# A decoder step whose MLP multiplies by Strassen-Winograd blocks: the block products of the down projection in another order

### Which function is being tuned?

```python
def sq_relu_mlp(x, w_up, w_down):
    h = jax.nn.relu(x @ w_up)
    return (h * h) @ w_down

h = h + sq_relu_mlp(rmsnorm(h, p["norm_mlp"][layer]), p["w_up"][layer], p["w_down"][layer])
```

### What does the change do?

The order of a group becomes P2 for four units, then the chains of four (P1, P6, P7, P4) for units 0 and 1 and for 2 and 3, then the chains of two (P5, P3). VectorE's weight sums move from "four steps ahead of the product" to a table, `SUM_STEPS`; its refills and ScalarE's get tables for the first, the second and the later groups. In the first group T3 is made from the block B12 that is loaded into T1's room, so T3 has no load of its own there; B11 and piece 0 are loaded ahead of B21, and the second B11 and B22 only at steps 1 and 3. The twelve spare buffers and the operands' rooms are laid out anew, with three added waits on ring stores: SP before piece 11, ScalarE before the high part of piece 7, VectorE before the first S2 sums. In the up projection the weights of pair 1 lie each within one tile of h, and SP waits for T3's second tile once instead of for its first and its third. At the end, VectorE makes the low parts of six tiles at the last six steps, two more behind them, and only then adds up all squares; ScalarE makes two high parts, two squares, then the other highs, then the other squares, in three buffers instead of two.

```diff
-FIRST_X, LATER_X = ("B21", "B11", "T1", "T2"), ("T3", "T4", "B22")
-LAST_WEIGHT_AT = ("A11", "A12", "S2", "S1", "S3", "A22", "S4")
+FIRST_X, LATER_X = ("B21", "T2", "B11", "T1"), ("T3", "T4", "B22")
+LAST_WEIGHT_AT = ("A11", "S3", "A12", "A22", "S2", "S4", "S1")
...
-NORM_TILES = (0, 2, 1, 3, 4, 6, 5, 7)
+NORM_TILES = (1, 3, 0, 2, 5, 7, 4, 6)
...
-    for products_of in (("P5", "P3"), ("P1", "P6", "P7", "P4")):
+    for products_of in (("P1", "P6", "P7", "P4"), ("P5", "P3")):
...
+SUM_STEPS = {0: (("S3", 0), ("S3", 1)), 1: (("S2", 0),), 2: (("S2", 1),), 8: (("S3", 2), ("S3", 3)),
+             10: (("S2", 2), ("S2", 3)), **{s: tuple((x, u) for x in ("S1", "S4a", "S4")) for s, u in (
+                 (14, 0), (15, 1), (18, 2), (19, 3))}}
...
+FIRST_DVE = (("low", "B11", 0, 1), ("exact", "T4", 2, 3), ("low", "T2", 3, 4), ("low", "T3", 5, 6), ("low", "T4", 7, 8),
+             ("exact", "T1", 9, 11), ("low", "T1", 12, 13), ("low", "B22", 16, 17))
+SECOND_DVE = (("exact", "T3", -8, -7), ("exact", "T2", -6, -5), ("low", "B21", -4, -3), ("exact", "T4", -2, -1),
+              ("low", "B11", 0, 1), ("low", "T2", 2, 3), ("low", "T3", 4, 5), ("low", "T4", 6, 7), ("exact", "T1", 8, 9),
+              ("low", "T1", 11, 12), ("low", "B22", 13, 13))
+LATER_DVE = (("low", "B21", -12, -11), ("exact", "T3", -8, -7), ("exact", "T2", -6, -5), ("exact", "T4", -4, -3),
+             ("low", "B11", -2, -1), ("low", "T2", 1, 2), ("low", "T3", 3, 4), ("low", "T4", 5, 6),
+             ("exact", "T1", 7, 8), ("low", "T1", 9, 11), ("low", "B22", 12, 13))
+FIRST_ACT = (("T2", 0, 0), ("T3", 1, 2), ("T4", 4, 5), ("T1", 10, 12), ("B22", 8, 9))
+LATER_ACT = (("B21", -16, -15), ("B11", -8, -7), ("T3", -6, -5), ("T2", -4, -3), ("T4", 0, 1), ("T1", 9, 10),
+             ("B22", 11, 12))
...
+BEFORE_DVE = [(what, x, 0, half) for what, x in (("low", "B21"), ("exact", "T3"), ("exact", "T2")) for half in range(2)]
+BEFORE_ACT = [(x, 0, half) for x in ("B11", "B21") for half in range(2)]
...
-    (12, "B21"), (13, "T1"), (14, "T1b"), (18, "B22"), (21, "B11"), (23, "T2"), (25, "T3"), (27, "T4"))]
+        (6, "B21"), (14, "B11"), (16, "T2"), (17, "T3"), (19, "T4"), (25, "T1"), (26, "T1b"), (30, "B22"))])
...
-        for j, names in ((0, ("A11", "A12")), (2, ("A21", "A22"))):
+        sp.wait_ge(self.x_exact, self.at("x_exact", EXACT_X["T3", 1]))
+        for names in (("A11", "A12"), ("A21", "A22")):
             for x in names:
                 self.raw_used(sp, x, 0)
-            sp.wait_ge(self.x_exact, self.at("x_exact", EXACT_X["T3", j]))
...
+            if i == PAIRS - 1:
+                sp.wait_ge(self.up_done, self.at("up_done", PRODUCT["P1", i]))
+                self.load_operand(sp, "B11", 0)
+                self.load_piece(sp, 0)
             self.store(sp, "C21", i - 1)
...
+        self.load_h(sp, 2)
+        self.load_piece(sp, 8)
         sp.wait_ge(self.up_done, self.at("up_done", PRODUCT["P6", last]))
-        self.load_h(sp, 1)
-        self.load_piece(sp, 6)
+        self.load_operand(sp, "T2", 0)
         sp.wait_ge(self.up_done, self.at("up_done", PRODUCT["P5", last]))
-        for x in ("T1", "T1b"):
-            self.load_operand(sp, x, 0)
-        self.load_h(sp, 2)
-        self.load_piece(sp, 7)
...
+        self.load_operand(sp, "T1", 0)
+        for n in (9, 10):
+            self.load_piece(sp, n)
+        self.load_h(sp, 4)
+        sp.wait_ge(self.a_stored[0], self.ring_stored(0))
+        self.load_piece(sp, 11)
         self.store(sp, "C22", last)
...
         sp.wait_ge(self.up_done, self.at("up_done", PRODUCT["P4", last]))
-        self.load_h(sp, 4)
+        self.load_operand(sp, "T4", 0)
         self.store(sp, "C21", last)
+        for t in (6, 1, 3):
+            self.load_h(sp, t)
...
+            if n == 7:
+                act.wait_ge(self.a_stored[3], self.ring_stored(3))
...
+            elif x == "S2" and u < 2:
+                dve.wait_ge(self.a_stored[1 + u], self.ring_stored(1 + u))
...
-            if self.latent_next and n in (103, 104, 105, 107):
-                norm_tile(normed)
-                normed += 1
+            if self.latent_next and n >= len(DOWN) - 6:
+                norm_low(n - len(DOWN) + 6)
         if self.latent_next:
-            for i in range(normed, KD):
-                norm_tile(i)
+            for i in range(6, KD):
+                norm_low(i)
+            for i in range(KD):
+                norm_add(i)
```

More of the change, by code:

```diff
@@ L1400, in down_sums @@
[L1400 to L1413, removed]
+    return [(x, n // D_STEPS, u) for x, u in SUM_STEPS.get(n % D_STEPS, ())]
+FIRST_DVE = (("low", "B11", 0, 1), ("exact", "T4", 2, 3), ("low", "T2", 3, 4), ("low", "T3", 5, 6), ("low", "T4", 7, 8),
+             ("exact", "T1", 9, 11), ("low", "T1", 12, 13), ("low", "B22", 16, 17))
@@ L1415, in down_refills, with at_steps @@
+FIRST_ACT = (("T2", 0, 0), ("T3", 1, 2), ("T4", 4, 5), ("T1", 10, 12), ("B22", 8, 9))
+LATER_ACT = (("B21", -16, -15), ("B11", -8, -7), ("T3", -6, -5), ("T2", -4, -3), ("T4", 0, 1), ("T1", 9, 10),
+             ("B22", 11, 12))
+def at_steps(tables, first):
     out = []
     for g in range(D_GROUPS):
[L1417 to L1431, removed]
@@ L1432, in down_refills @@
-    return sorted(out, key=lambda x: x[0])
+        for *what, a, b in tables[min(g, len(tables) - 1)]:
+            out += [(g * D_STEPS + s, (*what, g, half)) for half, s in enumerate((a, b))]
+    return [(-1, x) for x in first] + sorted(out, key=lambda x: x[0])
 def of_step(table, n):
     return [x for at, x in table if at == n]
-D_DVE, D_ACT = down_refills("dve"), down_refills("act")
+BEFORE_DVE = [(what, x, 0, half) for what, x in (("low", "B21"), ("exact", "T3"), ("exact", "T2")) for half in range(2)]
@@ L1903, in act @@
             square("C11", i)
+            if i == PAIRS - 1:
+                for half in range(2):
+                    high_operand("B11", 0, half)
             if i + 1 < PAIRS:
@@ L1919, in act @@
         square("C21", last)
-        for half in range(2):
-            high_operand("T1", 0, half)
         square("C12", last)
@@ L1927, in act @@
                 high_piece(n + D_LEAD)
+            if self.latent_next and n in (len(DOWN) - 6, len(DOWN) - 5):
+                norm_high(n - len(DOWN) + 6)
         if self.latent_next:
-            for i in range(KD):
-                norm_tile(i)
+            for i in range(2):
+                norm_square(i)
+            for i in range(2, KD):
+                norm_high(i)
+            for i in range(2, KD):
+                norm_square(i)
     def pe(self, pe):
@@ L2220, in exact_operand @@
             at = {y: self.down_half(y, half) for y in ("B11", "T1", "T2", "T3", "T4")}
-            for y in {"T1": ("T1", "T1b"), "T2": ("B11",), "T3": ("T2", "T3"), "T4": ("T4",)}[x]:
-                dve.wait_ge(self.operand_in[OPERAND_LOADS[y][0]], self.at("operand_in", OPERAND_IN[y, g]))
+            needs = {"T1": ("T1", "T1b"), "T2": ("B11",), "T3": ("T2", "T3" if g else "T1"), "T4": ("T4",)}[x]
+            for y in needs:
+                dve.wait_ge(self.operand_in[OPERAND_LOADS[y][0]], self.operand_there(y, g))
             if x in ("T2", "T4"):
@@ L2287, in dve @@
         take("C21", last)
-        for half in range(2):
-            exact_operand("T1", 0, half)
+        for _, x, g, half in BEFORE_DVE[2:4]:
+            exact_operand(x, g, half)
         take("C12", last)
-        normed = 0
+        for _, x, g, half in BEFORE_DVE[4:]:
+            exact_operand(x, g, half)
         for n in range(len(DOWN)):
```

95 lines of the change are left out of this document (43 added, 52 removed).

### What does the profiler show before the change?

The page is one execution under the profiler, slowest core; times in us unless marked ns, Lnnn a source line. Parts: engine busy times, 40 slices in busy tenths (PEclk is TensorE's granted clock), DMA queues, the critical chain, the costliest instruction groups (busy, mean ns, idle before and its releaser), DMA issues. The chain is left out here.

```text
span 2891.2 us, 56353 instructions
## 1 busy us (share of the span) xinstructions
PE 2704.9 (94%) x23298; PEld 2554.2 (88%) x23298; DVE 1730.5 (60%) x2428; ACT 969.4 (34%) x1622; POOL 900.5 (31%) x629
## 2 busy tenths in 40 slices
PE   6999999989899999999798999899998999899998
PEld 5998988888799998999797989766798999889997
DVE  6566666656743448787646666355466434478784
ACT  3122222223433334333313444333234334333332
POOL 2100000013434336565431110012134434365552
PEclk9999999999999999999899999899999999999998
DMA  4112111122233367666111101377222332775652
GB/s 112 48 56 59 54 54 54 45 84 83 79 114 101 107 215 245 186 192 204 34 43 45 31 26 37 113 271 270 81 89 90 99 111 97 240 245 177 198 178 81
DMA packets 370461, 335.89 MB, mean 116 GB/s; under 512 B 29392, under 2 KB 305664, under 8 KB 368160
## 3 DMA queue, kind: packets, MB, share of 16 engines
q1 hardware_dynamic: 334848, 275.24, 30.2%
q0 software_dynamic: 4608, 41.95, 3.7%
q10 hardware_dynamic: 30752, 14.99, 2.0%
HBM read 272.55 MB, written 59.57 MB: 115 GB/s over the span
## 5 line engine op out<-in xcount | busy, mean ns | idle before, releaser
L1745 POOL TENSOR_TENSOR d_lo<-d_raw,d_hi 128x512 fp32r<-128x512 f32 x224 | 401.9, 1813 | 335.7 <-DVE d_raw L2258 198.1
L1808 ACT ACTIVATE d_hi<-d_raw 128x512 fp32r<-128x512 f32 x224 | 131.1, 620 | 298.5 <-DVE d_raw L2258 296.4
L1960 PE MATMUL G<-T_lo,d_hi 128*128 128x262 f32 x768 | 221.1, 288 | 10.0 <-issue 5.5
L1960 PE MATMUL G<-T_lo,wS_hi 128*128 128x262 f32 x768 | 220.2, 287 | 10.1 <-DVE T_lo L2097 10.1
L1737 POOL TENSOR_TENSOR wA_lo<-wA_raw,wA_hi 128x512 fp32r<-128x512 f32 x92 | 121.3, 1320 | 340.8 <-DVE wS_raw L2112 295.7
L1960 PE MATMUL G<-T_hi,d_lo 128*128 128x262 f32 x768 | 220.5, 287 | 0.0
L1960 PE MATMUL G<-T_hi,d_hi 128*128 128x262 f32 x768 | 220.5, 287 | 0.0
L1960 PE MATMUL G<-T_hi,wS_hi 128*128 128x262 f32 x768 | 219.3, 286 | 0.0
L1960 PE MATMUL G<-T_hi,wS_lo 128*128 128x262 f32 x768 | 219.2, 285 | 0.0
L233 PE MATMUL G<-h_x_lo,w_hi 128*128 128x350 f32 x768 | 178.6, 341 | 13.8 <-DVE h_x_lo L295 10.1
L1960 PE MATMUL G<-B_lo,d_hi 128*128 128x262 f32 x576 | 166.9, 290 | 22.2 <-DVE h L2268 11.2
(11 more groups left out here) (471 smaller groups left out, 8279.9 us busy)
## 6 DMA issues: line engine op xcount, KB each, us to landing
d_raw<-in_w_down SPq DMA_DIRECT2D x192, 256.0 KB, 4.6
kept_a<-ring SPq DMA_DIRECT2D x128, 262.0 KB, 3.0
T_raw<-kept_a SPq DMA_DIRECT2D x32, 1048.0 KB, 8.4
B_raw<-kept_a SPq DMA_DIRECT2D x24, 1048.0 KB, 6.8
wA_raw<-in_w_up SPq DMA_DIRECT2D x96, 256.0 KB, 3.3
d_spare<-in_w_down SPq DMA_DIRECT2D x64, 256.0 KB, 6.6
T_second<-kept_a SPq DMA_DIRECT2D x8, 1048.0 KB, 8.4
wS_raw<-in_w_up SPq DMA_DIRECT2D x32, 256.0 KB, 3.7
```

The source lines that it names most:

```text
L1745: nc.gpsimd.tensor_tensor(self.d_lo[n % D_SLOTS][:, :, :], self.d_raw[n % D_SLOTS][:, :, :], self.d_hi[n % D_SLOTS][:, :, :], ALU.subtract ...
L1808: nc.scalar.activation(self.d_hi[n % D_SLOTS][:, :, :], self.d_raw[n % D_SLOTS][:, :, :], copy).then_inc(self.w_high, 1)
L1960: last = nc.tensor.matmul(self.bank(slot, c), w[u][:, j, :], moving[v][:, j, c * QUARTER:(c + 1) * QUARTER], start=(first and j == 0 and ( ...
```

### How fast was the old version?

| what | us |
|---|---|
| median of 3 runs | 2897.28 |
| lowest and highest run | 2892.17, 2900.75 |
| the profiled execution | 2893.01 |
| its span, first to last instruction | 2891.2 |
| TensorE busy in it | 2704.9 |
| VectorE busy | 1730.5 |
| ScalarE busy | 969.4 |
| GpSimd busy | 900.5 |

### What happened to the run time?

Faster: a run takes 1.7% less time than it did.

The changed kernel takes 2847.73 us (median of four runs, 2846.65 to 2851.79); the kernel before, timed once more beside it, 2897.76 (2892.17 to 2900.75). The ratio is 0.983, with a 95% interval of 0.981 to 0.985: 50 us or 1.7% less, where 40 were forecast. The profiled execution took 2846.65 us, its span is 2844.9.

What follows compares the result with a forecast made beforehand. TensorE bounds the kernel wherever fed; down-projection groups lie 68.3 us over. 2893.0 - 26.9 (later groups) - 16.7 (first) + 3.6 (turn) + 2.8 - 0.3 (up projection) = 2855.5, taken as 2857; range from 2837 to 2880 plus 2 for spread.

Steps and rivals of the forecast that it cites:

- The later groups: Six later down-projection groups: shorter VectorE steps remove TensorE's stalls, excess 32.9 to 6.0 us, gain 26.9 (bounds 10 and 33).
- I leave 1.0 us a group for lags: Later down-projection groups: allowance of 1.0 us a group for remaining lags, bounds 0 and 3.7.
- The limit of 2.2 us: Chain of two units in a later group: an add may be late by 2.93 - 0.69 = 2.2 us.
- VectorE against GpSimd: Rival, down projection: spread VectorE operations each meet one of GpSimd's, 94.1 us of VectorE a group, 2928 us; chance 0.05.
- The first groups: Each layer's first down-projection group: earlier B12 landing and shorter steps leave 9.4 us over; gain 16.7 for both.
- a bad sign: Sign of being wrong: ScalarE standing before piece 7, or groups above 84 us with VectorE operand operations near 2 us.
- The turn: Before the next block: VectorE's work behind the last add takes 13.0 us instead of 9.3, loss 3.6 (bounds 2.5 and 6).
- The start of the up projection: SP waits for T3's second tile, high T3 comes later, P7's wait grows: loss 1.4 us a layer, 2.8 together.
- nearly all stalls go: Rival, down projection: 3 us left in each first group and 0.3 in each later, 2840 us; chance 0.11.
- First groups unchanged: Rival: first down-projection groups stay about 17 us over each, 2872 us; chance 0.17.
- little change: Rival: first groups at 17 us over, later ones as before, 2888 to 2895 us; chance 0.05.

Runs made afterwards that it cites:

- the old order with spread steps: Kernel before with its product order kept, from the second group on P5's and P3's sums six steps ahead instead of four: 2867.23 us, ratio 0.990.
- one sum later: Changed kernel with SP's loads ahead of the first groups reordered, and in the first group S2 of unit 1 at step 4 instead of 2: 2834.62 us.
- the turn, second try: Changed kernel, first layer's last group: six square buffers, squares right behind high parts, seven low parts and six square adds in the last steps: 2844.74 us.

### Why the prediction came out as it did

**The later groups: the mechanism was right, the gain put too small.** The term that was mis-sized is "I leave 1.0 us a group for lags". It should have been 0.1: the six later groups take 492.4 us against 492.0 for their products, 0.4 over, where 6.0 was put. Adds do come late, as worked out; this is VectorE's add of P7 of unit 2 in the second group, and TensorE's first matmul that needs it:

```profile
1208.31 0.69 DVE L2279 TENSOR_TENSOR h<-h,G 128x524 f32<-128x524 f32 x1
...
1209.10 0.36 PE L1968 MATMUL G<-T_lo,d_hi 128*128 128x262 f32 x1
```

The product's last matmul ran from 1205.70 to 1205.98, so the add starts 2.3 us behind its end, and the next matmul starts 0.1 us behind the add's end and some 0.2 later than in a clean run. In the later groups nothing cost more than these two tenths. The limit of 2.2 us that the prediction gave was the right one; the allowance on top of it had no row behind it.

**VectorE against GpSimd.** The rival that ended slower needed operand operations of 2.1 us on average. The third group's, by form:

```profile
L2240 DVE TENSOR_TENSOR T_lo<-T_raw,T_hi 128x1048 fp32r<-128x1048 f32 x8 | 12.6, 1575 | 0.0
...
L2240 DVE TENSOR_TENSOR B_lo<-B_raw,B_hi 128x1048 fp32r<-128x1048 f32 x6 | 9.0, 1508 | 0.0
L2236 DVE TENSOR_TENSOR T_raw<-T_raw,T_raw 128x1048 f32<-128x1048 f32 x4 | 6.0, 1512 | 0.0
...
L2236 DVE TENSOR_TENSOR T_raw<-T_raw,T_second 128x1048 f32<-128x1048 f32 x2 | 3.6, 1794 | 0.0
L2236 DVE TENSOR_TENSOR T_raw<-B_raw,T_raw 128x1048 f32<-128x1048 f32 x2 | 2.5, 1244 | 0.0
```

33.7 us for 22, 1.53 each, where the second group of before had 1.70 (its shortest form stands in the earlier trace rows, 1.24). Judged by these lengths, spreading the work didn't make the two engines meet more often. By the Trainium skill's page "SBUF — State Buffer", section "Who interferes with whom", one of two such operations that overlap is held until the other is through; the trace agrees that both lengths occur on either engine (1.24 and 2.35 us on VectorE, 1.28 and 2.36 on GpSimd), and its mean of 1.53 says what the rule alone can't: how much the meetings cost, and that was less than before.

**The first groups: the sum right, its parts not.** Forecast 9.4 over, of which 7.4 waits and 2.0 clock; measured 10.2 and 8.8, of which 5.3 waits in each and 5.1 and 3.4 clock (half the length of the spells at 1.2 GHz, a little of which lies in the waits). Two errors met, and that they cancelled is luck. The prediction let P1's own wait lie "inside" P6's. It did: TensorE waited 2.06 and then 3.27 where one wait of 6.7 was put; but in the first layer each of the two came with a spell at 1.2 GHz, and while TensorE runs slower it waits less. Its chain (B12's landing, three pairs of operations, four steps, the add) held to 0.6 us. ScalarE did stand before piece 7, 3.76 us, which the last part of the prediction would have called a bad sign; it was covered, as its own working had said, since P6 of unit 1, the product that needs piece 7, started at 1094.16.

**The turn: 4.3 instead of 3.6.** The copy was overpriced (0.70, not 1.35) and the sums underpriced (1.34, not 1.165), so the two errors partly cancelled. The price of 1.165 was read from rows where sums and low parts stand by turns. The working counted operations and left out that seven sums in a row each wait for the sum before.

**The start of the up projection: 1.9 instead of 2.8 less 0.3.** The step that came true is that high T3 waits for A12 behind it on ScalarE, with 1.29 us in the first layer and 2.07 in the second (1.70 became 3.77). The wait of 1.33 behind it vanished in both layers; the stretch grew by 0.4 only in the first and by 1.5 in the second.

**What no term had.** 3.5 us came from stretches whose instructions are the same, 2.2 of them ahead of the first up projection and 1.2 behind the last product. Nothing that was run ties them to the change: the stretch ahead of the first up projection, which has the same instructions in all kernels, took 721.2 to 725.1 us in their traces. In all, 2857 lay 9.3 us above the median: 8.8 are the lines of the table, and the rest is the step from the trace to the median, 1.5 put and 1.1 measured.

**The rivals.** Of the rival "nearly all stalls go" the half on the later groups came true (0.1 a group, 0.3 put) and the half on the first groups didn't. It had 0.11; as one case it was tied to the first groups, which made it less likely than its better half was. "First groups unchanged" and "little change" fell; that the bunching was the cause in the later groups is what the old order with spread steps shows.

### What carries over to other kernels?

Where an engine that is only 81% busy (69.39 of 85.73 us) holds up the bound one, look at the longest step of its hand-made order, not at its sum: two moves in its tables, by two steps each, gave 25 us here with the order of products as it was. Work put behind the last product is paid at a turn that waits for all engines (gaps of 14.8, 10.9 and 9.1 us); lay it in the slack of the last steps, and put other work between operations that each need the result of the last. In a full queue, the load whose landing starts a chain goes first: 5.1 and 6.2 us earlier in the two layers shortened the two first groups by 8.2 and 3.2 us, in the first of them by 3.9 us of waits and 4.4 of TensorE's own time at the lower clock.

### What did the runs show of the hardware?

The granted clock fell with some short waits and not with others. In the first group of the changed kernel a wait of 2.06 us came with a spell at 1.2 GHz; with the loads moved, one of 1.48 left the clock at 2.4 GHz throughout (1.00), and one of 2.79 in the second layer brought it to 0.96 over the group. A stretch that no edit touched varies too: 32 us of the attention of the next block, counted from the same point of it, in two of the kernels above (one sum later; the turn, second try):

```profile
1822.24:1854.24 32.00, 25.14 (x147) 20.53 (x146) 10.26 (x34) 6.05 (x11) 7.02 (x8) 0.89 0.76 279
...
1823.03:1855.03 32.00, 25.85 (x117) 21.32 (x115) 6.93 (x26) 3.92 (x7) 7.03 (x8) 0.63 0.69 250
```

0.89 and 0.63, with 147 and 117 matmuls done. Over the whole stretch from the turn to the second down projection the lower level cost 20.5 to 32.8 us (half the length of each spell), so one trace can't show a gain of a few microseconds elsewhere; a pair of kernels timed side by side could.
